# A hybrid decoder layer: attention weights that serve two query tiles per load, and a new order of angles, memory keys, selection and transposes

### What does this kernel compute?

```python
proj = x @ w_in
x_m, z_m, q_a, k_a, v_a, z_a, q_c, z_c = _split_cols(proj, IN_SPLITS)
x_conv = jax.nn.silu(_causal_conv(x_m, mlstm_conv_w, mlstm_conv_b))
...
out_m = (h + mlstm_skip * x_conv) * jax.nn.silu(z_m)
qa = _rotary(q_a.reshape(bsz, s, MOBA_HEADS, MOBA_HEAD_DIM), positions)
ka = _rotary(k_a.reshape(bsz, s, MOBA_HEADS, MOBA_HEAD_DIM), positions)
...
out_a = _moba_attention(qa, ka, va).reshape(bsz, s, MOBA_WIDTH) * jax.nn.silu(z_a)
...
out_c = _memory_attention(qc, mem, w_mem_kv).reshape(bsz, s, MEM_WIDTH) * jax.nn.silu(z_c)
mixed = jnp.concatenate([out_m, out_a, out_c], axis=-1) @ w_out
x = _layer_norm(DEEPNORM_ALPHA * x + mixed, ln_g, ln_b).astype(x.dtype)
```

### What was edited?

The weights of `q`, `qc`, `za` and `zc` now serve two tiles per load, so the list of weight loads shrinks from 30 to 22, and the last nine get slots by hand. The gates of tile 1 are computed in the attention of tile 0, those of tile 3 (and `za` of tile 2) in the attention of tile 2; each tile's gates have their own place in memory. Queries of tile 1 move into the last mLSTM stage. Angles 2 and 3 are computed earlier, memory keys between the keys of tile 3, the selection of tile 2 ahead of its attention, and the last transposes among the first gates.

```diff
-    twice = ("xm", "zm", "k", "v")
+    twice = ("xm", "zm", "k", "v", "q", "qc", "za", "zc")
...
-    wl += [("km", 0, 0), ("vm", 0, 0), ("q", 0, 0), ("qc", 0, 0)]
-    for T in range(4):
-        wl += [("za", 0, T), ("zc", 0, T)] + ([("q", 0, T + 1), ("qc", 0, T + 1)] if T < 3 else [])
+    wl += [("km", 0, 0), ("vm", 0, 0)]
+    for p in range(2):
+        wl += [("q", 0, p), ("qc", 0, p), ("za", 0, p), ("zc", 0, p)]
+    slot = [g % 3 for g in range(len(wl) - 9)] + [1, 0, 2, 1, 0, 1, 0, 1, 2]
...
+    def queries(j, cs, ccs):
+        return [e for c, cc in zip(cs, ccs) for e in tile("q", c, j) + tile("qc", cc, j)]
...
-        kv(0, (2, 3)) + [(0, ("ldx", 2))] + kv(1, range(4)) + [(0, ("ldx", 3)), (0, ("halo", 2))] + xs(2, range(8), range(8))
+        kv(0, (2, 3)) + [(0, ("ldx", 2))] + kv(1, range(4)) + [(0, ("ldx", 3)), (0, ("halo", 2))] + with_angles(xs(2, range(8), range(8)), (2,))
...
-        xs(3, range(4, 8)) + with_angles(tiles("zm", 2), (2, 3)) + [(4 * MM, ("conv", c, 3)) for c in range(8)] + half_tiles("zm", 0, 3)
+        xs(3, range(4, 8)) + with_angles(tiles("zm", 2), (3,)) + [(4 * MM, ("conv", c, 3)) for c in range(8)] + half_tiles("zm", 0, 3)
...
-        kv(2, range(4)) + [(0, ("ldx", 4)), (0, ("ldm",))] + kv(3, range(4)) + [(0, ("ldx", 5)), (0, ("trl", 0))]
-        + tiles("km", 0) + tiles("vm", 0) + tiles("q", 0) + tiles("qc", 0)]
+        [(0, ("ldm",))] + kv(2, range(4)) + [(0, ("ldx", 4))] + tile("k", 0, 3) + tile("km", 0, 0) + tile("km", 1, 0) + tile("k", 1, 3) + tile("km", 2, 0) + tile("km", 3, 0)
+        + tile("k", 2, 3) + tile("v", 0, 3) + tile("k", 3, 3) + [(0, ("kmr", 3)), (0, ("trl", 0))] + tile("v", 1, 3) + tile("v", 2, 3) + tile("v", 3, 3) + [(0, ("ldx", 5))] + tile("q", 0, 0) + tile("vm", 0, 0) + tile("q", 1, 0) + tile("vm", 1, 0) + tile("q", 2, 0) + tile("q", 3, 0) + [(0, ("trl", 1))] + tiles("qc", 0)
+        + queries(1, range(4), range(4)) + [(0, ("trl", 2))]]
...
-        plan += [e for _, e in tiles("za", T) + tiles("zc", T)] + [("ldx", 4 + T + 2)] * (T < 2)
...
+        if T == 0:
+            plan += [("st1", 3), ("st2", 3), ("hn", 3, 0)]
+            z = [tile(kind, c, 0) for kind in ("za", "zc") for c in range(4)]
+            plan += [e for c in range(3) for _, e in z[c]]
+            for h in range(4):
+                plan += [("tr", 3, h)] + [("hn", 3, h + 1)] * (h < 3) + [e for _, e in z[3 + h]]
+            plan += [("spill", 3), ("ldln",), ("ldwo",), ("kmb",), ("ldcat", 0)]
+            plan += [e for _, e in z[7]] + [("ldx", 6)]
+        elif T == 2:
+            plan += [("ldw", wl.index(("zc", 0, 1)))] + weave(queries(3, range(4), range(4)) + tiles("zc", 2), sel2)
...
-        if T < 3:
-            fill += [(0, ("trl", T + 1))] + tiles("q", T + 1) + [(0, ("ldwo",))] * (T == 0)
+        if T == 0:
+            fill += tiles("za", 1) + tiles("zc", 1) + [(0, ("ldx", 7))]
+        elif T == 1:
+            sel2, sel = [({"sg": 2.0, "smax": 1.5, "spen": 5.0, "sT": 1.0}[e[0]], e) for _, e in sel], []
+        elif T == 2:
+            fill += tiles("za", 2) + tiles("zc", 3) + tiles("za", 3) + [(0, ("ldcat", 2))]
...
-        if T < 3:
-            fill += tiles("qc", T + 1)
+        if T == 1:
+            fill += queries(2, range(4), range(4)) + [(0, ("trl", 3))]
...
-        QC = view(104800, [P, 4, 512])
+        QC = [view(104800, [P, 4, 512]), view(96560, [P, 4, 512])]
...
-        Z = view(180656, [P, 2, 4 * 512]).rearrange("p g (c d) -> p g c d", c=4)
+        Z = [view(o_, [P, 2, 4 * 512]).rearrange("p g (c d) -> p g c d", c=4) for o_ in (180656, 33024 + 2 * 8192, 180656, 57600)]
...
-        CATA = [view(197168, [P, 8, 512])] * 3 + [view(73984, [P, 8, 512])]
+        CATA = [view(o_, [P, 8, 512]) for o_ in (197168, 197168, 65792, 73984)]
```

More of the change, by code:

```diff
@@ L133, in tile @@
             g = wl.index((kind, c // 4, j // 2 if kind in twice else j))
-            if g + 3 < len(wl):
-                ev.append((0, ("ldw", g + 3)))
+            later = [k for k in range(g + 1, len(wl)) if slot[k] == slot[g]]
+            if later and wl[later[0]] != ("zc", 0, 1):
+                ev.append((0, ("ldw", later[0])))
         return ev
@@ L260, in make_plan @@
     for T in range(4):
-        plan += [e for _, e in tiles("za", T) + tiles("zc", T)] + [("ldx", 4 + T + 2)] * (T < 2)
+        sel = []
+        if T in (1, 2):
+            sel = [(0.8, ("sg", T + 1))] + [(0, ("smax", T + 1, k)) for k in range(4)] + [(0, ("spen", T + 1))]
+            sel += [(0.3, ("sT", T + 1, h)) for h in range(4)]
+        if T == 0:
[8 more added lines that the diff above has]
+            plan += [("ldw", wl.index(("zc", 0, 1)))] + weave(queries(3, range(4), range(4)) + tiles("zc", 2), sel2)
         end = idx + sum(1 for it in items if it[1] == T)
         main = []
[L264 to L268, removed]
         main += [(0.4, ("sc", idx)), (0.4, ("sc", idx + 1))]
@@ L276, in make_plan @@
             main.append((0.3, ("pv", idx)))
-            if extra:
-                main += extra.pop(0)
             it = items[idx]
@@ L298, in make_plan @@
                 o += osl(i)
-            o += [(0, ("ln2", 4 * T - 1))] + ([(0, ("ldcat", T))] if T < 3 else [])
+            o += [(0, ("ln2", 4 * T - 1))] + ([(0, ("ldcat", T))] if T == 1 else [])
             if sel:
@@ L315, in make_plan @@
     plan.append(("ln2", 15))
-    return plan, wl, items, heads
+    return plan, wl, slot, items, heads
 def build_nc(counts):
@@ L351, in build_nc @@
     memT_v = memT_d.rearrange("(kc p) t -> p kc t", p=P)
-    PLAN, WL, ITEMS, HEADS = make_plan()
+    PLAN, WL, SLOT, ITEMS, HEADS = make_plan()
     W_COL = {"xm": 0, "zm": 1024, "q": 2048, "k": 2560, "v": 3072, "za": 3584, "qc": 4096, "zc": 4608}
@@ L443, in build_nc @@
         QA = [view(100704, [P, 4, 512]), view(92464, [P, 4, 512])]
-        QC = view(104800, [P, 4, 512])
+        QC = [view(104800, [P, 4, 512]), view(96560, [P, 4, 512])]
         WO = view(108896, [P, 16, 1024])
         XROW = [view(141664, [P, DM], F32), view(145760, [P, DM], F32), view(0, [P, DM], F32), view(4096, [P, DM], F32)]
-        LNG, LNB = view(96560, [P, DM], F32), view(149856, [P, DM], F32)
+        LNG, LNB = view(191104, [P, DM], F32), view(149856, [P, DM], F32)
         GSB = view(158128, [P, 16, 8], F32)
@@ L475, in build_nc @@
         d_wos = sig("d_wos", 16)
-        d_cats, d_catl = sig("d_cats", 16), [sig("d_catl%d" % k, 16) for k in range(2)]
+        d_cats, d_catl = sig("d_cats", 16), [sig("d_catl%d" % k, 16) for k in range(4)]
         d_xr = [sig("d_xr%d" % k, 16) for k in range(4)]
@@ L496, in wslot @@
         def wslot(kind, c, j):
-            g = WL.index((kind, c // 4, j // 2 if kind in ("xm", "zm", "k", "v") else j))
-            return g, g % 3
+            g = WL.index((kind, c // 4, j if kind in ("km", "vm") else j // 2))
+            return g, SLOT[g]
         def xslot(kind, j):
@@ L732, in scores @@
                         w.wait_ge(*bank.is_free(("qc", h, T)))
-                        mm = pe.matmul(ps[b][:], KMT[:, h, half * P:(half + 1) * P], QC[:, h, :], start=True, stop=True)
+                        mm = pe.matmul(ps[b][:], KMT[:, h, half * P:(half + 1) * P], QC[T % 2][:, h, :], start=True, stop=True)
                     elif kind == "w":
@@ L818, in output @@
                         w.wait_ge(*d_wo["w"])
-                        w.wait_ge(*d_catl[T // 3][T])
+                        w.wait_ge(*d_catl[T][T])
                         w.wait_ge(*bank.is_free(("ot", 8 * T + 7)))
@@ L876, in evacuate @@
                         else:
-                            dst = Z[:, int(kind == "zc"), c, :]
+                            dst = Z[j][:, int(kind == "zc"), c, :]
                             if j == 0:
@@ L881, in evacuate @@
                                 w.wait_ge(*cbf[14, 3])
+                            elif j == 1:
+                                w.wait_ge(*bank.is_full(("qc", 3, 1)))
+                            elif j == 2:
+                                w.wait_ge(*bank.is_free(("o", 7, 1)))
                             else:
-                                w.wait_ge(*bank.is_free(("o", 8 * j - 1, 1)))
+                                w.wait_ge(*bank.is_full(("za", 3, 2)))
                         act.activation(out=dst, in_=src[:], func=AF.Silu).then_inc(*bank.freed(key))
@@ L893, in evacuate @@
                         elif kind == "qc":
-                            dst, src_ = QC[:, c, :], src[:]
+                            dst, src_ = QC[j % 2][:, c, :], src[:]
                             if j == 0:
                                 w.wait_ge(*bank.is_free(("tr", 2, 3)))
+                            elif j == 1:
+                                w.wait_ge(*bank.is_full(("U", 15, 3)))
                             else:
-                                w.wait_ge(*bank.is_full(("s", LAST_M[j - 1])))
+                                w.wait_ge(*bank.is_full(("s", LAST_M[j - 2])))
                         elif kind == "km":
```

(18 more changed lines are left out.)

### Where does the old version spend its time?

How to read it: one execution, slowest core, us unless ns; L and a number is a source line. 1 busy time by engine, 2 the same in 40 slices (tenths; PEclk the granted TensorE clock), 3 DMA queues, 4 the chain that set the end, 5 groups by cost and what they waited for, 6 DMA issues and landing times.

```text
span 767.6 us, 14131 instructions; the slowest of 8 cores (755.4 to 767.6 us)
## 1 busy us (share of the span) xinstructions
PE 670.0 (87%) x4464; PEld 355.5 (46%) x4464; DVE 406.8 (53%) x950; ACT 362.9 (47%) x680; POOL 166.0 (22%) x207
## 2 busy tenths in 40 slices
PE   5889999889986988947977568999999999999895
PEld 5445565445543644523444324554444444444442
DVE  5214668986686658947237107751654422332356
ACT  0265457455774685413575424444544455555400
POOL 8001123471243324733244003000210000000000
PEclk9999999999997999979889969999999999999998
DMA  8944446479773373699997998427842140110132
GB/s 99 144 98 57 55 58 96 55 100 172 97 128 59 86 105 44 83 177 158 153 154 171 309 169 120 114 99 173 130 81 86 56 165 0 31 54 29 56 137 82
DMA packets 55015, 81.32 MB, mean 106 GB/s; under 512 B 6688, under 2 KB 45856, under 8 KB 53792
## 3 DMA queue, kind: packets, MB, share of 16 engines
q0 software_dynamic: 45872, 44.57, 43.7%
q1 hardware_dynamic: 9072, 35.85, 14.4%
HBM read 110.30 MB, written 18.87 MB: 168 GB/s over the span
## 4 chain that ended last, share of the span: by engine, by line
PE 66%; DMA 14%; DVE 9%; issue 5%; ACT 3%; POOL 2%; DVEq 0%; ACTq 0%; SPq 0%; POOLq 0%
PE ps L612 18%; PE ps L823 15%; DMA arena<-w_in 13%; PE ps L606 7%; PE ps L780 5%; PE ps L744 3%; PE ps L746 3%; PE ps L623 3%; PE ps L711 1%; PE ps L699 1%; DVE arena L1096 1%; PE ps L792 1%; DMA arena<-pos 1%; DVE arena L1095 1%; DVE km L1223 1%
## 5 line engine op out<-in xcount | busy, mean ns | idle before, releaser
L612 PE MATMUL ps<-arena 128*128 128x512 bf16 x896 | 249.4, 389 | 20.7 <-DVE arena L1163 9.7
L989 ACT ACTIVATE arena<-ps 128x512 bf16<-128x512 f32 (+1 forms) x176 | 100.6, 577 | 103.1 <-PE ps L746 53.4
L823 PE MATMUL ps<-arena 128*128 128x512 bf16 x512 | 128.3, 384 | 0.8 <-ACT arena L998 0.8
L612 PEld LDWEIGHTS ps<-arena 128*128 128x128 bf16 x896 | 81.3, 100 | 74.2 <-issue 31.3
L606 PE MATMUL ps<-arena 128*128 128x512 bf16 x384 | 94.2, 391 | 15.4 <-DMA arena<-w_in 13.0
L780 PE MATMUL ps<-arena 128*128 128x129 bf16 x672 | 67.6, 222 | 7.2 <-ACT arena L989 5.1
L823 PEld LDWEIGHTS ps<-arena 128*128 128x128 bf16 x512 | 45.8, 98 | 48.3 <-issue 8.3
L1362 POOL DMA_DIRECT2D arena<-w_in x31 | 27.7, 896 | 180.9 <-PE ps L612 123.8
L780 PEld LDWEIGHTS ps<-arena 128*128 128x128 bf16 x672 | 46.5, 98 | 40.9 <-issue 21.4
L884 ACT ACTIVATE arena<-ps 128x512 bf16<-128x512 f32 x64 | 37.7, 597 | 55.6 <-PE ps L606 42.6
L1173 DVE SCALAR_TENSOR_TENSOR arena<-arena,ps 128x257 f32<-128x257 f32 x120 | 52.5, 480 | 21.0 <-PE ps L699 20.4
(11 more groups left out here) (155 smaller groups left out, 937.1 us busy)
## 6 DMA issues: line engine op xcount, KB each, us to landing
arena<-w_in POOLq DMA_DIRECT2D x27, 1024.0 KB, 12.1
arena<-x SPq DMA_DIRECT2D x16, 512.0 KB, 3.7
y<-arena SPq DMA_DIRECT2D x16, 512.0 KB, 2.6
arena<-xT POOLq DMA_DIRECT2D x7, 1024.0 KB, 17.2
wob_s<-w_out POOLq DMA_DIRECT2D x8, 512.0 KB, 6.9
catm_s<-arena SPq DMA_DIRECT2D x4, 1024.0 KB, 6.1
arena<-catm_s SPq DMA_DIRECT2D x4, 1024.0 KB, 8.5
arena<-wob_s SPq DMA_DIRECT2D x1, 4096.0 KB, 27.8
```

What stands on the lines that cost most here:

```text
L612: mm = pe.matmul(ps[b][:], WR[sl][:, kc, cs], X[xslot(kind, j)[1]][:, kc, :], start=kc == 0, stop=kc == 7)
L823: mm = pe.matmul(ps[b][:], src, WO[:, kc, half * 512:(half + 1) * 512], start=kc == 0, stop=kc == 15)
L989: act.activation(out=E[:, idx % 4, lo:hi], in_=ps[BANK["s", idx]][:, lo:hi], func=AF.Exp, scale=SC128).then_inc(*bank.freed(("s", idx)))
```

### How fast was the old version?

| what | value |
|---|---|
| median of 3 runs | 763.38 us |
| profiled execution, its own time | 769.18 us |
| span of the slowest core (core 4) | 767.6 us |
| TensorE busy | 670.0 us (87%) |
| VectorE, ScalarE, GpSimd busy | 406.8, 362.9, 166.0 us |
| chain of waits: TensorE, DMA, VectorE | 66%, 14%, 9% of the span |
| weight loads from `w_in` of 1 MB each | 27, median 12.1 us to landing |
| mean granted TensorE clock, core 4 | 0.958 |

### What was expected?

TensorE was taken to bound the kernel, busy 670.0 of the profiled 767.6 us, so only its idle time could move. 763.4 - 44 gained + 30 lost is about 749, stated as 750 us, range 735 to 767.

### Faster or slower?

About level: a run takes 0.26% less time than it did.

The kernel after the change takes 761.19 us (median of 9 runs, 760.44 to 763.24) against 763.37 us (762.72 to 764.95); the ratio is 0.9974, 95% interval [0.9962, 0.9986]. It is faster by 2.2 us (0.3%, small but clear of the noise), where 13 were forecast.

The account below looks back on a forecast made before the run.

Parts of the forecast that it names:

- 44 us gained: TensorE's idle time: 29.5 us of stalls, about 9 of slow matmuls behind them, 5 of smaller weight waits.
- 30 lost: Table loads and gates on ScalarE in the attentions, transposes and late gate loads: about 29-30 us lost.
- The angles' stall: mLSTM stage: TensorE's 8.44 us stall, ending on the load of positions, goes because positions load a stage earlier.
- the last two places: Stalls for the memory values' weights (8.12 us) and second pair of gate weights (12.97 us), both counted as gained.
- all 29.5 us: The three TensorE stalls of 8.44, 8.12 and 12.97 us, counted as gained in full.
- Slow matmuls behind the stalls: On TensorE, matmuls run slow at first after each stall: 2.9 us each time, about 9 us gained in all.
- smaller waits for weights: Some smaller weight waits on TensorE go, adding 5 us to the gain.
- Table loads hold up the third tile's attention: Third tile's attention: 12 gates of 4.4 us on ScalarE against 3.1 of TensorE cost 16 us.
- In the first tile's attention they cost hardly anything: First tile's attention: eight gates at 5.1 us make 41 us, hardly more than before, since the transposes leave.
- The transposes: Moved out of the first tile's attention into the gates ahead, where they cost about 6 us.
- Two late gate loads: Two gate weight loads are still requested late, costing about 7 us.
- Slower, 774 us: Nearly all 51 us of table loads reach TensorE while late gate loads wait as before; chance of slower 0.20.

### Why was the prediction wrong?

Forecast was 750 us, from 44 us gained and 30 lost; measured were 761.19 us, a sixth of the forecast change. The time lies inside the range of 735 to 767 us, but that range also held the old 763.4, so this says little.

The main cause of the small gain: all that is left of it comes from the earlier angles, and the rest of the change costs more than it gives, because gates woven among exponentials make ScalarE load tables 56 times instead of 20. The kernel before with the angles moved alone took 756.3 us; the kernel after with the angles put back took 769.7 us, slower than the kernel before on the same chip (ratio 1.0081 [1.0057, 1.0104]); the kernel after with the gates copied instead of passed through SiLU, so that no tables change there, took 744.8 us, and with 12 of its gates in one block instead of woven 750.4 us. These loads were foreseen at about their price. What the sum had wrong is the gain that was to outweigh them. What the shared weights are worth alone, no run shows.

- **The angles' stall goes (8.44 us, with slow matmuls behind it about 11).** Right. The stretch of TensorE's timeline with the third tile's mLSTM projections fell from 74.2 to 64.3 us, the one before it grew by 1.0. The gain adds up: 7 us alone on the kernel before, about 8.5 us in the kernel after.
- **"The change ... needs no weights in the last two places that were not requested long before, so I count all 29.5 us as gained."** This is the step that failed. It holds for the second pair of gate weights, whose 12.97 us are gone. It fails for the memory values' weights: the wait of 8.12 us is 7.94 us on the same core, 5.6 to 10.8 us over the eight. Their slot comes free only with the last key tile, as before, and GpSimd requests them behind its part of that tile's rotation: on core 4 the request goes out 13.8 us before TensorE can go on, where it was 13.0 before the change (on core 2 at 314.73 us, and TensorE waited until 331.35). With the memory values used later, behind the first queries, the wait is one of 9.3 us for the next weights instead (762.0 us in all). It is the group of transfers in this stretch that is late, not one place in the order.
- **Slow matmuls behind the stalls and smaller waits for weights (14 us more).** In part. The last mLSTM stretch, to which the memory values' stall belongs, gave 8 us net of the moved queries, where the stall, the slow matmuls behind it and most of the smaller waits make about 15. These 8 us are not that stall: on core 4 two smaller waits of 4.1 us went, and the granted clock rose from 0.90 to 0.95. With 12 us in the first tile's attention and 9 by the angles, the large gains come to 29 us, where 44 were counted.
- **Table loads hold up the third tile's attention (16 us).** Right in mechanism and size: this stretch lost 17 us net of moved work, and 14.1 of it came back when the gates were copied without tables, 13.9 when the same SiLUs stood in one block ahead of it. ScalarE was busy 51.57 of the first 53.92 us there. The Trainium skill, "ScalarE: Activation LUTs", section "Table sets: the hidden batching unit", gives the rule that this order breaks: functions of one set belong together. The traces agree: the block version drops 24 loads and takes 750.4 us against 761.2.
- **In the first tile's attention they cost hardly anything.** Right in sum (39.9 us after, 41 forecast), but part of the reason was not seen: without the loads that stretch takes 26.2 us, and TensorE then waits 10.4 us for the mLSTM's output from memory, so 9.5 of 13.7 us return one stretch later.
- **The transposes cost about 6 us among the first gates.** Right: 20.5 us against 14.0, of which 2.6 are the moved work itself.
- **Two late gate loads cost 7 us.** Too much: waits of 1 to 3 us.
- **Slower, 774 us, if all 51 us of loads reach TensorE.** It did not happen: 36 loads (46.2 us) were added, and without the gates' loads the kernel took 16 us less.

So the losses (about 23 us of 30) were close, and the gain was oversized. Added over all stretches of TensorE's timeline (medians of the cores in one profiled execution of each kernel) the change gives about 7 us, by the runs 2.2. The remaining 5 us are of another kind: the prediction took its stalls from a profiled execution of 769.18 us but subtracted them from the median of 763.4, and the stretches use that same execution as baseline, which flatters the change. With the angles-alone kernel as baseline the stretches give +5.5 us and the runs +4.9.

### What carries over to other kernels?

Fewer weight loads pay only where a load is waited for: here the second gates' wait of 12.97 us went, and the memory values' of 8 us stayed, because their slot came free as late as before. So look first when each slot comes free, and which other transfers will be requested at that moment. When a function with another table is moved between exponentials as filler, count two table loads an instruction (2.57 us here) against ScalarE's free time in that very stretch, and put such tiles side by side instead. When a change of many parts moves little, run its smallest independent part alone and the rest without it: here one part was worth 7.1 us and the whole 2.2.

### What was not expected of the hardware?

A table load takes 1283 ns in every trace here, and almost nothing is lost around it: on core 4 of the kernel after a load starts at 526.00 us, SiLU at 527.29, the next load at 527.90, the next exponential at 529.20. The Trainium skill, "ScalarE: Activation LUTs", section "What ACT_TABLE_LOAD costs", gives a drain of about 1380 ns on top, 2.66 us for a switch. By that a gate between exponentials would cost about 5.9 us, an estimate from the section's 2.66 us and the 0.60 us of a gate. This trace shows 3.2, and the measurement decides.

In the kernel with the gates copied, the 1 MB load of the mLSTM's output was requested 0.83 us behind a 4 MB load on the same queue, and TensorE waited for it until 31.05 us after its request; the median of the four such loads in the kernel after is 5.6 us from request to landing. That the 4 MB ahead of it are the cause is not shown by a run.
